# Conformer and RG-LRU layer with mixture of experts: who makes the low halves, and where the taps and gates stand

### What does this kernel compute?

```python
z = rms_norm(h, g_mix) @ w_in                     # 256 tokens, D = 1024, w_in 1024 x 6144
u_rnn, u_gelu, c_val, c_gate, z_ga, z_gb = split(z)
v = causal_depthwise_conv(u_rnn, 4 taps)
r = sigmoid(block_diag(v, w_r)); i = sigmoid(block_diag(v, w_i))
log_a = 8 * r * log_sigmoid(a_param); a = exp(log_a)
hh = scan(a, sqrt(-expm1(2 * log_a)) * i * v)      # h[t] = a[t] h[t-1] + b[t]
y_a = (hh * gelu(u_gelu)) @ w_rnn_out
c = causal_depthwise_conv(c_val * sigmoid(c_gate), 31 taps)
y_b = silu(layer_norm(c)) @ w_conf_out
h = h + (sigmoid(z_ga) * y_a + sigmoid(z_gb) * y_b) @ w_out
t = rms_norm(h, g_ffn)                             # then 32 experts, group top 1, expert top 2
out = rms_norm(h + sum_e combine[:, e] * ((silu(t @ w_gate[e]) * (t @ w_up[e])) @ w_down[e]))
```

### What does the change do?

- GpSimd makes the low halves of panels 2 to 27, 34 and 35 (before: 4 to 23); VectorE makes the others. The loads that stood in GpSimd's queue move to SyncE.
- The sigmoid of c_gate goes to PSUM (`gate_acc`) and the product reads it there. ScalarE's copy of u_rnn no longer waits for VectorE; the first taps of the 4-tap convolution are calls of their own, later on.
- On VectorE the LRU scale, the products with the gate, the 4-tap convolutions and the input gate stand earlier among the 31-tap steps, and the decay gate is moved among the last ones. Eight scans become one over 2048 elements, with the decay set to zero at each chunk's first token.
- ScalarE's order from z_ga to y_b is changed; the second channel sum comes behind the first y_a panel.
- The normalised input is made in column halves. Expert gate and up weights are read as 4 KB runs per partition (before: 1 KB), and the residual copy for the experts is stored in the matching order.

```diff
-POOL_LO = range(SEG, K_YA)
+POOL_LO = list(range(2, K_YB)) + [K_WOUT + 2, K_WOUT + 3]
...
             def take_conformer(k):
+                if k % 2 and k > 3:
+                    act.wait_ge(dve_cmul, k // 2 * 2 - 2)
...
-                    d = cpad[:, c, CONVW - 1:] if k % 2 == 0 else gateA[:, c, :]
+                    d = cpad[:, c, CONVW - 1:] if k % 2 == 0 else gate_acc(k // 2, j)
...
             def take_rnn(i):
 
-                if i >= 2:
+                for c in (2 * i, 2 * i + 1):
+                    act.wait_ge(pe_chunk, 3 * KC + c + 1)
+                    act.activation(bufA[:, c, RNNW - 1:], ps[:, c % 4, 0:T], ACT.Copy).then_inc(act_evac, 1)
+
+            def rnn_first_taps(i):
+                act.wait_ge(act_evac, 3 * KC + 2 * i + 2)
+                if i < 2:
+                    act.wait_ge(dve_cmul, 2 * i + 6)
+                else:
                     act.wait_ge(dve_conv4, (i - 1) * 2)
...
-                if k >= 1:
-                    weight_hi(k + 3)
+                if k in (K_RNN, K_RNN + 1):
+                    rnn_first_taps(k - K_RNN)
+                if k in (K_RNN + 3, K_RNN + 4):
+                    rnn_first_taps(k - K_RNN - 1)
...
-                    v.tensor_tensor(cpad[:, c, CONVW - 1:], cpad[:, c, CONVW - 1:], gateA[:, c, :], ALU.mult
+                    v.tensor_tensor(cpad[:, c, CONVW - 1:], cpad[:, c, CONVW - 1:], gate_acc(i, c % 2), ALU.mult
...
+            def decay_gate():
+                v.wait_ge(act_lru, 4 * KC + 1)
+                link(v.memset(bufC[:, :, 0:1], 0.0))
+                v.scalar_tensor_tensor(out=bufB[:, :, :], in0=bufB[:, :, :], scalar=1.0, in1=bufA[:, :, 0:T],
+                                       op0=ALU.add, op1=ALU.mult).then_inc(dve_lru, 1)
...
-            conformer_conv(1, {20: lambda: gated(2), 26: lambda: gated(3)})
-            conformer_conv(2, {4: lambda: rnn_conv(0), 10: lambda: rnn_conv(1), 17: lambda: rnn_conv(2),
-                               25: lambda: rnn_conv(3)})
-            conformer_conv(3, {17: input_gate})
...
+            conformer_conv(1, {2: lru_scale, 8: lambda: gated(2), 16: lambda: gated(3)})
+            conformer_conv(2, {3: lambda: rnn_conv(0), 7: lambda: rnn_conv(1), 12: lambda: rnn_conv(2),
+                               18: lambda: rnn_conv(3)})
+            conformer_conv(3, {9: input_gate, 26: decay_gate})
...
-            for c in range(KC):
-                last = step(v.tensor_tensor_scan(bufB[:, c, :], bufC[:, c, :], bufD[:, c, :], 0.0,
-                                                 ALU.mult, ALU.add))
-            v.wait_ge(dve_step, last)
+
+            link(v.tensor_tensor_scan(flat(bufB), flat(bufC), flat(bufD), 0.0, ALU.mult, ALU.add))
...
-            weight_lo(K_GA + 8)
-            weight_lo(K_GA + 9)
...
-                if k == K_YA - 1:
-                    pe.wait_ge(act_sq, 1)
-                    channel_sums(bufB, 5)
 
             pe.wait_ge(dve_split, 4 + 1)
             for k in range(K_YA, K_YB):
                 split_panel(k, bufA_r, bufG_r, evac_bank)
+                if k == K_YA:
+                    pe.wait_ge(act_sq, 1)
+                    channel_sums(bufB, 5)
...
-                        src = (w_gate, w_up)[h][0, bass.ds(e, 1), :, :].rearrange("a (k p) n -> p (a k) n", p=P)
+                        src = (w_gate, w_up)[h][0, bass.ds(e, 1), :, :].rearrange("a (p k) n -> p (a k) n", p=P)
```

More of the change, by code:

```diff
@@ L136, in build @@
         gmix = bufD[0:1, 0:4, :].rearrange("p a b -> p (a b)")
-        gmix_all = ps[:, 0:2, :].rearrange("p a b -> p (a b)")
         u_tok = bufC[:, :, :].rearrange("p (t a) b -> p t (a b)", t=TC)
@@ L273, in build @@
         SEG_RNN, SEG_GELU, SEG_CVAL, SEG_CGATE, SEG_GA, SEG_GB = range(6)
+        C_CHUNKS = (range(KC // 2), range(KC // 2, KC))
         C_HALVES = (slice(0, KC // 2), slice(KC // 2, KC))
@@ L279, in conv_acc, with gate_acc @@
             return ps[:, 6 + i % 2, j * T:(j + 1) * T]
+        def gate_acc(i, j):
+            return ps[:, 4 + i % 2, j * T:(j + 1) * T]
         def rnn_acc(i, j):
@@ L285, in uT_pair, with by_stride @@
             return t[:, 2 * b:2 * b + 2, :].rearrange("p a b -> p (a b)")
+        def by_stride(row):
+            return row.rearrange("p (k a) -> p a k", k=KC)
         def unit(u):
@@ L317, in load_unit @@
                     if part < 2:
-                        src = (w_gate, w_up)[h][0, bass.ds(e, 1), :, :].rearrange("a (k p) n -> p (a k) n", p=P)
+                        src = (w_gate, w_up)[h][0, bass.ds(e, 1), :, :].rearrange("a (p k) n -> p (a k) n", p=P)
                         src = src[:, part * KC // 2:(part + 1) * KC // 2, :]
-                        d = dst.rearrange("p a (k n) -> p (a k) n", n=4 * FE)[:, :, (2 * j + h) * FE:(2 * j + h + 1) * FE]
+                        d = dst[:, j, h * D:(h + 1) * D].rearrange("p (k n) -> p k n", n=FE)
                     else:
@@ L352, in _ @@
                         sp.dma_start(vecs[r:r + v.shape[0], :], v).then_inc(vec_in, 16)
+                if k == 5:
+                    for w, v in enumerate((lru_w_r, lru_w_i)):
+                        sp.dma_start(lruw[:, w, :, :], v[0].rearrange("h i j -> i h j")).then_inc(lruw_in, 16)
+                if k == K_GB:
+                    sp.dma_start(wrt[:, :, 0:NG], rows_by_chunk(w_group_router[0])).then_inc(router_in, 16)
+                    sp.dma_start(wrt[:, :, NG:], rows_by_chunk(w_expert_router[0])).then_inc(router_in, 16)
+                    sp.dma_start(brt[:, 0:NG], bcast(b_group_router, 0, P)).then_inc(router_in, 16)
+                    sp.dma_start(brt[:, NG:], bcast(b_expert_router, 0, P)).then_inc(router_in, 16)
                 if K_RNN <= k < K_GA:
@@ L432, in _ @@
                                   pattern=[[-1, QUAD], [0, SLOTS]], channel_multiplier=1))
[L434 to L440, removed]
             for k in POOL_LO:
@@ L492, in weight_hi, with take_panel @@
                                ).then_inc(act_whi, 1)
-            def take_panel(k, func, dst, before=None):
+            def take_panel(k, func, dst):
                 for m in (2 * k, 2 * k + 1):
@@ L498, in take_panel @@
                     act.wait_ge(pe_chunk, KC + m + 1)
-                    if before:
-                        before(c)
                     act.activation(dst[:, c, 0:T], ps[:, m % 4, 0:T], func).then_inc(act_evac, 1)
             def take_ga(p):
-                take_panel(K_GA + p, ACT.Sigmoid, gateA, before=lambda c: act.wait_ge(dve_cmul, c + 1))
+                take_panel(K_GA + p, ACT.Sigmoid, gateA)
             def take_gb(p):
@@ L513, in _ @@
                 weight_hi(k)
-            act.wait_ge(dve_labs, 1)
-            act.activation(lsc[:, 1, :], lsc[:, 0, :], ACT.Exp, scale=-1.0).then_inc(act_lexp, 1)
-            ready(ACT.Sigmoid, 3)
             def first_taps(i):
@@ L526, in take_rnn, with lru_exp @@
             def take_rnn(i):
-                if i >= 2:
+                for c in (2 * i, 2 * i + 1):
[6 more added lines that the diff above has]
+                else:
                     act.wait_ge(dve_conv4, (i - 1) * 2)
                 for c in (2 * i, 2 * i + 1):
[L531 to L534, removed]
                     act.activation(rnn_acc(i, c % 2), bufA[:, c, 0:T], ACT.Identity, scale=par[:, c, R_RCW:R_RCW + 1],
                                    bias=par[:, c, R_RCB:R_RCB + 1]).then_inc(act_tap, 1)
+            def lru_exp():
+                act.wait_ge(dve_labs, 1)
+                act.activation(lsc[:, 1, :], lsc[:, 0, :], ACT.Exp, scale=-1.0).then_inc(act_lexp, 1)
+                ready(ACT.Sigmoid, 3)
             act.wait_ge(gp_step, 7)
@@ L547, in _ @@
                     first_taps(0)
+                if k >= 1:
+                    weight_hi(k + 3)
+                if k == 4:
+                    lru_exp()
                 if k == 5:
@@ L562, in _ @@
                                bias=par[:, c, row:row + 1]).then_inc(act_lru, 1)
-            weight_hi(K_GA + 3)
-            take_ga(0)
             act.wait_ge(dve_lsc, 1)
@@ L571, in _ @@
                                ).then_inc(act_lru, 1)
-            weight_hi(K_GA + 4)
+            weight_hi(K_GA + 3)
+            take_ga(0)
             for c in range(KC):
@@ L576, in _ @@
                                ).then_inc(act_lru, 1)
+            weight_hi(K_GA + 4)
             take_ga(1)
-            weight_hi(K_GA + 5)
             act.wait_ge(dve_lru, 1)
@@ L581, in _ @@
             act.activation(bufB[:, :, :], bufC[:, :, :], ACT.Square).then_inc(act_lru, 1)
+            weight_hi(K_GA + 5)
             take_ga(2)
@@ L589, in _ @@
             take_gb(0)
+            weight_hi(K_YA)
             take_gb(1)
-            weight_hi(K_GA + 8)
-            weight_hi(K_GA + 9)
             act.wait_ge(dve_lru, 4)
             act.activation(bufA_r[:, :, 0:T], bufG[:, :, :], ACT.Copy).then_inc(act_split, 1)
-            take_gb(2)
             act.wait_ge(dve_cent, 1)
```

(89 more changed lines are left out.)

### Where does the old version spend its time?

How to read it: one execution, slowest core, us unless ns; L and a number is a source line. 1 busy time by engine, 2 the same in 40 slices (tenths; PEclk the granted TensorE clock), 3 DMA queues, 4 the chain that set the end, 5 groups by cost and what they waited for, 6 DMA issues and landing times.

```text
span 525.8 us, 8134 instructions
## 1 busy us (share of the span) xinstructions
PE 498.1 (95%) x3161; PEld 356.6 (68%) x3161; DVE 272.1 (52%) x538; ACT 229.0 (44%) x327; POOL 110.7 (21%) x65
## 2 busy tenths in 40 slices
PE   8999993998989999999989999999999999999994
PEld 6999993997989999999963453535345353534531
DVE  3889999999949867786372212021221202122123
ACT  4855450758694777444432241413214141421414
POOL 3359963596768000000000000000000000000000
PEclk8999998799989999999999999999999999999998
DMA  8877887252434557769996999999999999999942
GB/s 275 269 210 240 286 270 242 78 163 81 155 104 143 176 186 240 241 214 327 315 378 221 363 359 372 372 350 370 356 367 372 371 359 362 372 372 364 357 178 80
DMA packets 116006, 143.37 MB, mean 273 GB/s; under 512 B 3965, under 2 KB 106429, under 8 KB 115978
## 3 DMA queue, kind: packets, MB, share of 16 engines
q1 hardware_dynamic: 115544, 141.77, 80.5%
q0 software_dynamic: 432, 1.21, 0.9%
q10 hardware_dynamic: 2, 0.00, 0.0%
HBM read 141.91 MB, written 1.05 MB: 272 GB/s over the span
## 4 chain that ended last, share of the span: by engine, by line
PE 72%; DVE 19%; ACT 5%; POOL 1%; issue 1%; DMA 1%; DVEq 0%; POOLq 0%; ACTq 0%
PE ps L1298 21%; PE ps L1335 11%; DVE ps L786 10%; PE ps L1101 6%; PE ps L1250 6%; PE ps L1102 6%; PE ps L1103 6%; PE ps L1281 6%; DVE ring_r L717 2%; DVE cpad L773 2%; ACT ring_r L491 1%; PE ps L1092 1%; PE ps L1147 1%; PE ps L1136 1%; DMA ring<-in_w_in 1%
## 5 line engine op out<-in xcount | busy, mean ns | idle before, releaser
L1101 PE MATMUL ps<-u_hi,ring_r 128*128 128x256 f32 x368 | 106.7, 290 | 11.4 <-ACT bufA L533 8.5
L446 POOL TENSOR_TENSOR ring_r<-ring,ring_r 128x1024 fp32r<-128x1024 f32 x40 | 101.1, 2559 | 42.6 <-ACT ring_r L491 42.6
L1102 PE MATMUL ps<-u_lo,ring_r 128*128 128x256 f32 x368 | 105.9, 288 | 0.0
L1103 PE MATMUL ps<-u_hi,ring_r 128*128 128x256 f32 x368 | 105.9, 288 | 0.0
L786 DVE SCALAR_TENSOR_TENSOR ps<-cpad,par,ps 128x256 f32<-128x256 f32 x232 | 91.9, 477 | 1.1 <-ACT ps L523 1.1
L1298 PE MATMUL ps<-ring,xslot 128*64 128x512 f32 x384 | 85.1, 594 | 0.0
L1101 PEld LDWEIGHTS ps<-u_hi,ring_r 128*128 128x128 f32 x368 | 72.6, 197 | 12.1 <-issue 10.8
L997 DVE SCALAR_TENSOR_TENSOR y_lo<-ps,wslot,y_hi 128x1024 fp32r<-128x1024 f32 x16 | 20.5, 1284 | 105.5 <-ACT y_hi L665 105.5
L1102 PEld LDWEIGHTS ps<-u_lo,ring_r 128*128 128x128 f32 x368 | 72.5, 197 | 0.1
L1103 PEld LDWEIGHTS ps<-u_hi,ring_r 128*128 128x128 f32 x368 | 72.5, 197 | 0.0
L491 ACT ACTIVATE ring_r<-ring 128x2048 fp32r<-128x2048 f32 x35 | 66.8, 1908 | 9.2 <-DMA ring<-in_w_in 4.6
(11 more groups left out here) (230 smaller groups left out, 777.9 us busy)
## 6 DMA issues: line engine op xcount, KB each, us to landing
ring<-in_w_in SPq DMA_DIRECT2D x24, 1024.0 KB, 5.2
ring<-in_w_gate SPq DMA_DIRECT2D x48, 512.0 KB, 8.3
ring<-in_w_up SPq DMA_DIRECT2D x48, 512.0 KB, 8.8
ring<-in_w_down SPq DMA_DIRECT2D x40, 512.0 KB, 7.6
ring_high<-in_w_gate SPq DMA_DIRECT2D x16, 512.0 KB, 8.4
ring_high<-in_w_up SPq DMA_DIRECT2D x16, 512.0 KB, 9.0
ring_high<-in_w_down SPq DMA_DIRECT2D x16, 512.0 KB, 7.6
ring<-in_w_rnn_out SPq DMA_DIRECT2D x4, 1024.0 KB, 5.0
```

Of the source, the lines that this page charges most:

```text
L446: gp.tensor_tensor(ring_r[:, MIX_SLOT + k % SEG, cols], ring[:, MIX_SLOT + k % SEG, cols], ring_r[:, HI_SLOT + k % SEG, cols].bitcast(F32) ...
L1101: pe.matmul(dst, w_hi(k), x_hi(k), start=(k == 0), stop=False)
L1102: pe.matmul(dst, w_hi(k), x_lo(k), start=False, stop=False)
L1103: last = pe.matmul(dst, w_lo(k), x_hi(k), start=False, stop=(k == KC - 1))
```

### What were the times without the change?

| | |
|---|---|
| median of three runs | 529.47 us (529.14 to 529.9) |
| the profiled execution | 527.89 us, span 525.8 us |
| busy, PE / DVE / ACT / POOL | 95% / 52% / 44% / 21% |
| PE idle before L1101 | 11.4 us, of it 8.5 released by ACT bufA L533 |
| PE idle, 150 to 200 us | none (50.00 us busy of 50.00) |
| channel sums L1147 just ahead of y_a | 182.06 to 185.5 us |
| PE busy, 290 to 490 us (experts) | 200.0 us of 200.0 |
| GB/s, 290 to 490 us | 364 to 370 |

### Faster or slower?

The kernel now needs 1.4% less time.

The changed kernel takes 522.02 us, median of four runs (520.92 to 524.23), against 529.68 us for the kernel before on the same chip, whose four executions took 529.14, 529.47, 529.9 and, in a slow state that the ratio leaves out, 622.38 us. The ratio is 0.9864 with a 95% interval of 0.9823 to 0.9905: 7.7 us faster by the medians, about half of the 14 us that were forecast. The time lies 1 us inside the forecast range of 509 to 523 us and 6.5 us above its point. The profiled execution took 524.23 us, with a span of 522.2 us.

What follows compares the result with a forecast made beforehand. TensorE was taken to set the time in both halves; gains of 11, 3, 1.5, 1.5 and 1 us made about -18, less waits at y_a and the layer norm, net -14: 515.5 us, range 509 to 523.

Steps and rivals of the forecast that it cites:

- The 4 KB packets move nothing among the experts: Among the experts: TensorE shows no gap over 200 us, weights already arrive in time, so 4 KB packets gain nothing.
- The removed wait and the clock behind it: Mixer, from 84 us: TensorE's 8.4 us stop behind ScalarE's u_rnn copy and about 2.5 us of half clock go, -11 us.
- The gap at 144 us and the slower clock behind it: Mixer: TensorE's 1.85 us gap behind ScalarE's exponentials, with the clock dip behind it, gives -3 us.
- Small waits near 105 us: Mixer: TensorE's small waits for GpSimd and ScalarE near 105 us give -1.5 us.
- the low halves taken from VectorE ahead of w_out: Ahead of w_out: low halves that leave VectorE give -1 us.
- The halved input: At the start of the kernel: making the input in halves gives -1.5 us.
- VectorE delivers the operand of y_a near 164 to 167 us: At y_a: VectorE, done at 181.7 us before, gains too and has the operand ready near 164 to 167 us.
- The gain at the product with the gate: VectorE: two instructions took 4.08 us beside GpSimd against 0.76 alone; about 7 us gained over the kernel with its sisters.
- the long scan: VectorE, ahead of y_a: the one scan was taken at the same 13.3 us as before.
- TensorE is at y_a near 162 us and waits 2 to 5 us for that operand: At y_a: TensorE arrives near 162 us, the second channel sum moved behind, and waits 2 to 5 us for VectorE.
- the one or two us forecast around the layer norm: Around the layer norm: TensorE waits one or two us more, taking back part of the gain.
- GpSimd could pace the kernel: Strongest way to slower: collisions push all 26 GpSimd panels to 6.8 us, time about 541 us; slower by over 0.2%: chance 0.04.

### Why was the prediction half right?

The forecast was 515.5 us, 14 us less than before, within 509 to 523 us; the changed kernel took 522.02 us. That it fell inside the range, by 1 us, is in part luck: the range allowed for waits of TensorE behind VectorE, and the wait that came had another size and another path.

The main cause of the measured gain is the wait taken from ScalarE's copy of u_rnn. That edit alone, in the kernel before, gave 520.95 us against 528.84 us. The main cause of the missing half is a new collision of VectorE with GpSimd: the LRU scale was moved among the taps, beside GpSimd's subtractions, where its 16 instructions take 11.9 us instead of 3.2 us. With the scale and the low halves of panels 2 and 3 put back to their old places the changed kernel took 516.16 us against 523.94 us, close to the forecast.

- *The 4 KB packets move nothing among the experts.* Right. Packets fell from 116,006 to 70,870 and the rate of the transfers rose from about 370 to 410 GB/s, but from the first expert matmul to the end both kernels take 254.4 us. The weights had been in time before.
- *The removed wait and the clock behind it give 11 us.* The mechanism and the size were right up to the small LRU products: with that edit alone TensorE reached them 11.3 us earlier, counted from the first panel. To the first expert matmul 8.9 us of it were left (258.7 to 249.8). The changed kernel as a whole was 9.9 us ahead at the LRU products, and 5.0 us at the experts.
- *The gap at 144 us and the slower clock behind it give 3 us.* The gap went in the changed kernel, but TensorE waited 1.6 us for the last taps just behind, and its lead stayed at 10 us (9.9 at the LRU products, 10.1 at the first channel sums).
- *Small waits near 105 us give 1.5 us, the low halves taken from VectorE ahead of w_out 1 us.* The first didn't come: TensorE's wait for GpSimd there was 1.0 us before and 0.9 us after, and from 100 to 130 us it was idle for 3.4 us before and 3.3 us after. Of the second, the wait of 0.7 us for a low half of VectorE is gone.
- *The halved input gives 1.5 us.* Not seen. The first panel started anywhere from 11.1 to 14.7 us, with either form of the input.
- *VectorE delivers the operand of y_a near 164 to 167 us.* This is the step that failed: it ended at 174.3 us (169.82 + 4.44). The gain at the product with the gate was as forecast (at most 0.42 us each, before up to 2.62 us), by a source in PSUM. The same kind of collision was not counted where the change creates it: the scale's move among the taps was put at nothing. The scale grew by 8.7 us; the three large instructions behind the scan took 4.28, 4.05 and 4.44 us instead of 2.3 us each, 5.9 us together, as GpSimd is still at the low halves of panels 22 and 23 there and goes on to those of y_a; before, it was done with panel 23 at 169.5 us, ahead of these three (the first began at 172.41 us). The other way, the long scan took 6.5 us where 13.3 us had been carried over. 8.7 + 5.9 - 6.8 gives 7.8 us, against the 7 to 10 us by which the forecast date was missed. It is a rough sum, as this trace also began 1.4 us later than the one before.
- *TensorE is at y_a near 162 us and waits 2 to 5 us for that operand.* The forecast's own terms give 165 us (185.5 less 3.4 for the channel sums and 17 for the gains ahead of y_a), and so a wait of at most 2 us. It came otherwise: the operand was ready at 174.3 us and TensorE reached y_a only at 179.5 us. In place of that wait, TensorE waited 1.4 and 2.8 us for GpSimd's low halves of panels 22 and 23 (z_gb) and 1.6 us for the last taps, and ran at a reduced clock behind (0.72 of full from 172 to 178 us). Of the one or two us forecast around the layer norm nothing came: from 190 to 210 us it was idle for 0.2 us. From the first channel sums to y_a its lead over the kernel before fell from 10.1 to 3.8 us, the moved channel sums left out. The root was the same lateness: ScalarE stood 5.2 us in line for the decay gate, and made the high half of panel 22 only afterwards. With the scale's series left out the waits for GpSimd fell from 5.0 to 1.0 us and the time to 515.23 us.
- *GpSimd could pace the kernel.* It did not as a whole: where VectorE ran only taps, a panel took 4.8 us against TensorE's 5.8 us, and only between 152 and 172 us did it take 9.8 us. But there it was GpSimd that TensorE waited for.

The Trainium skill, page "SBUF — State Buffer", section "SBUF: two separate sides", describes the pair of ports that VectorE and GpSimd share as "an exclusive lock", which a VectorE operation with two inputs in SBUF contends for when GpSimd's operation reads SBUF. The traces agree: 0.17 us instructions took up to 2.35 us beside GpSimd's subtractions, while the taps, with one input in PSUM, took 477 ns before and 478 ns after.

The parts don't add up one by one. Putting the copy's wait back into the changed kernel cost only 1.3 us (525.26 against 523.94 us), 2.8 us from the first panel to the experts. The likely reason is that VectorE, held by the scale, was late anyway; no run put the wait back with the scale at its old place. One scan instead of eight is worth about 5 us: with eight the changed kernel took 528.04 us. As they stand, all parts but the copy's edit cost about 4 us together in that stretch (253.7 against 249.8 us); with the scale back in place they bring 4.3 us (245.5). How much the low halves of panels 24 to 27 cost by their move to GpSimd wasn't tried by itself.

### What carries over to other kernels?

When work moves on or beside VectorE, look at what GpSimd does in that stretch: a chain of tiny instructions with their inputs in SBUF can pay a whole GpSimd instruction several times (here 4 of 16, 8.7 us together), so it belongs where GpSimd is idle, and operations that must stand beside it do well with one input in PSUM. A removed wait is worth what the next engine in line can follow up: here the edit was worth 8 us by itself and 1 to 3 us beside a late VectorE.

### What was not expected?

- One scan over 2048 elements took 6.5 us. Eight over 256 took 13.3 us before and 17.64 us beside a GpSimd that was busy throughout, 0.66 us at the shortest and 2.8 us at the longest. Beside a busy GpSimd most of the short ones take about as long as one of its subtractions does there (median 2.8 us). The long one took only 1.2 us more than eight times 0.66 us, while the longest subtraction of GpSimd in that trace took 6.5 us.
- The start of a run, up to the first panel, differed by 3.6 us between profiles. Differences of medians of 1 or 2 us between such kernels say little unless the stretch is compared too.
